# The position bias of a neighbourhood attention: one run of floats per partition and head, read by TensorE as overlapping rows

**Profiler page.** How to read it: one execution, slowest core, us unless ns; L and a number is a source line. 1 busy time by engine, 2 the same in 40 slices (tenths; PEclk the granted TensorE clock), 3 DMA queues, 4 the chain that set the end, 5 groups by cost and what they waited for, 6 DMA issues and landing times.

```text
span 907.1 us, 16911 instructions
## 1 busy us (share of the span) xinstructions
PE 816.7 (90%) x6384; PEld 771.2 (85%) x6384; DVE 615.3 (68%) x872; ACT 422.7 (47%) x664; POOL 108.1 (12%) x119
## 2 busy tenths in 40 slices
PE   3499998943798999999997999999998999999996
PEld 2399996633697999999997999996787999999995
DVE  3965777799856888965447766568735766666444
ACT  4344364320435666655334454545244566666332
POOL 0200117167010000000001100032000000000000
PEclk9799996555898999999998999996579899999999
DMA  9999985310363898855553998762415466665511
GB/s 360 336 223 318 327 290 170 96 45 1 123 178 90 249 275 271 251 187 210 190 186 96 322 314 279 263 209 70 123 41 139 127 180 179 181 183 185 216 46 47
DMA packets 165390, 171.83 MB, mean 189 GB/s; under 512 B 11546, under 2 KB 147683, under 8 KB 164323
## 3 DMA queue, kind: packets, MB, share of 16 engines
q1 hardware_dynamic: 156707, 139.79, 49.7%
q0 software_dynamic: 8640, 31.46, 9.9%
HBM read 170.18 MB, written 1.05 MB: 189 GB/s over the span
## 4 chain that ended last, share of the span: by engine, by line
PE 79%; DVE 13%; DMA 3%; ACT 2%; issue 1%; SPq 1%; DVEq 0%; POOLq 0%; ACTq 0%
PE acc L1066 51%; PE big L1066 13%; PE aux L1194 2%; DVE mod_acc L782 2%; DMA ada_raw<-in_ada_w 2%; PE big L1217 2%; PE aux L1118 1%; PE big L1328 1%; PE acc L1222 1%; DVE gq_l L281 1%; DVE w_lo L712 1%; DVE gk_l L281 1%; PE acc L1340 1%; DVE ze L287 1%; DMA w_raw<-in_even_w_in 1%
## 5 line engine op out<-in xcount | busy, mean ns | idle before, releaser
L1066 PE MATMUL acc<-h_hi,w_hi 128*128 128x256 f32 x1248 | 360.0, 288 | 16.3 <-DVE h_lo L762 14.8
L1066 PE MATMUL acc<-h_lo,w_hi 128*128 128x256 f32 x1248 | 357.0, 286 | 0.0
L1066 PE MATMUL acc<-h_hi,w_lo 128*128 128x256 f32 x1248 | 356.7, 286 | 0.0
L712 DVE TENSOR_TENSOR w_lo<-w_raw,w_hi 128x1024 fp32r<-128x1024 f32 x220 | 263.2, 1221 | 112.4 <-ACT w_hi L482 112.2
L482 ACT ACTIVATE w_hi<-w_raw 128x1024 fp32r<-128x1024 f32 x220 | 224.3, 1049 | 105.3 <-PE big L1066 62.5
L1066 PEld LDWEIGHTS acc<-h_hi,w_hi 128*128 128x128 f32 x1248 | 243.4, 195 | 18.5 <-issue 16.4
L1066 PEld LDWEIGHTS acc<-h_lo,w_hi 128*128 128x128 f32 x1248 | 243.4, 195 | 0.6 <-issue 0.5
L1066 PEld LDWEIGHTS acc<-h_hi,w_lo 128*128 128x128 f32 x1248 | 243.3, 195 | 0.0
L722 DVE SCALAR_TENSOR_TENSOR mod_acc<-ada_raw,cact,mod_acc 128x1024 f32<-128x1024 f32 x80 | 103.6, 1298 | 23.5 <-DMA ada_raw<-in_ada_w 23.3
L1066 PE MATMUL big<-hid_hi,w_hi 128*128 (+1 forms) x352 | 97.3, 276 | 0.0
L1066 PE MATMUL big<-hid_lo,w_hi 128*128 (+1 forms) x352 | 97.3, 276 | 0.0
(11 more groups left out here) (186 smaller groups left out, 960.4 us busy)
## 6 DMA issues: line engine op xcount, KB each, us to landing
w_raw<-in_ffn_w_up SPq DMA_DIRECT2D x88, 512.0 KB, 5.0
ada_raw<-in_ada_w POOLq DMA_DIRECT2D x60, 512.0 KB, 5.3
w_raw<-in_ffn_w_down SPq DMA_DIRECT2D x44, 512.0 KB, 3.9
w_raw<-in_odd_w_in SPq DMA_DIRECT2D x40, 512.0 KB, 4.5
w_raw<-in_even_w_in SPq DMA_DIRECT2D x32, 512.0 KB, 8.8
ada_raw<-in_ada_w SPq DMA_DIRECT2D x20, 512.0 KB, 3.8
ada_first<-in_ada_w SPq DMA_DIRECT2D x5, 1024.0 KB, 8.2
w_raw<-in_even_w_out SPq DMA_DIRECT2D x8, 512.0 KB, 5.3
```

The costliest lines, as they stand in the source:

```text
L712: dve.tensor_tensor(w_lo[:, n % SPLIT, part], w_raw[:, n % RAW, part], w_hi[:, n % SPLIT, part].bitcast(F32), ALU.subtract).then_inc(s_lo, 1)
L1066: ins = pe.matmul(dst, lhsT, rhs, start=start and n == 0, stop=stop and n == 2, skip_group_check=True)
```

**Old kernel.**

| what | us |
|---|---|
| time, median of 3 (lowest to highest) | 915.97 (915.16 to 916.63) |
| profiled execution: time of its span | 907.1 |
| TensorE, VectorE, ScalarE busy in the span | 816.7, 615.3, 422.7 |
| the 16 bias transfers: issued on SyncE | 48.96 to 56.03 (8) and 57.28 to 68.92 (8) |
| one bias transfer, 96 KB, from issue to landing (median) | 7.3 |
| half a unit of weights, 512 KB, from issue to landing, 40 to 90 us (median) | 9.2 |
| DMA traffic 55 to 60, 65 to 70, 70 to 75, 75 to 80 us | 195, 211, 220, 361 GB/s |

**Computes.**

```python
rpb_col = rpb[:, :, col_idx - col[:, None] + NA_KC - 1]       # rpb is (8 heads, 15, 31)
def row_block(args):
    ...
    bias = rpb_col[:, rs + jnp.arange(kr) - r + NA_KR - 1]
    s = jnp.einsum('bchd,bicjhd->bhcij', q_row, k_win) * scale + jnp.transpose(bias, (0, 2, 1, 3))[None]
    p = jax.nn.softmax(s.reshape(B, H, GRID_W, kr * NA_KC), axis=-1).reshape(s.shape)
...
z = h @ even_w_in[e]                                          # 256x1024 @ 1024x4096
```

**Change tried.** The 16 transfers become two, one for each half of the partitions. Each brings for every partition and head one run of 5 * 31 + 64 = 219 floats, in place of six rows of 64 that overlap in the table. TensorE's moving operand is then a view with a stride of 31 floats between rows, so that the six rows overlap in SBUF. A matmul now covers one head (384 columns) instead of 512 columns, so there are eight in place of six; VectorE's additions go with them, and four stand after unit 9 and four after unit 11 (before: four and two).

```diff
-        nflip = at("nflip", [P, NA_HEADS, 6, GRID_W], F32, arena + 56 * K)
+        RPB_RUN = 5 * (2 * NA_KC - 1) + GRID_W
+        nflip = at("nflip", [P, NA_HEADS, 224], F32, arena + 56 * K)
...
-                for h in range(NA_HEADS):
-                    src = bass.AP(na_rpb.tensor, na_rpb.offset + first + h * (2 * NA_KR - 1) * rpb_rows,
-                                  [[1, GRID_W], [rpb_rows, 6], [1, GRID_W]])
-                    sp.dma_start(nflip[rr * GRID_W:(rr + 1) * GRID_W, h], src).then_inc(s_bias, 16)
+                src = bass.AP(na_rpb.tensor, na_rpb.offset + first,
+                              [[1, GRID_W], [(2 * NA_KR - 1) * rpb_rows, NA_HEADS], [1, RPB_RUN]])
+                sp.dma_start(nflip[rr * GRID_W:(rr + 1) * GRID_W, :, 0:RPB_RUN], src).then_inc(s_bias, 16)
                 project(even_w_in[0], EI, 7 + rr, skip=6 + rr)
...
-                    act.wait_ge(bias_kept, 6)
+                    act.wait_ge(bias_kept, NA_HEADS)
...
-                    mask = consts[:, C_NAT:C_NAT + GRID_W].unsqueeze(1).to_broadcast([P, 8, GRID_W])
-                    dve.tensor_tensor(nbias[:].rearrange("p h e c -> p (h e) c")[:, 8 * b:8 * b + 8, :],
-                                      big[:, b % 4, :].rearrange("p (e c) -> p e c", c=GRID_W), mask,
+                    mask = consts[:, C_NAT:C_NAT + GRID_W].unsqueeze(1).to_broadcast([P, 6, GRID_W])
+                    dve.tensor_tensor(nbias[:, b], big[:, b % 4, 0:6 * GRID_W].rearrange("p (e c) -> p e c", c=GRID_W), mask,
                                       ALU.add).then_inc(bias_kept, 1)
...
-            keep_bias(4, 6)
+            keep_bias(4, NA_HEADS)
...
-                    pe.matmul(big[:, b % 4, :], consts[:, C_FLIP:C_FLIP + P],
-                              nflip[:].rearrange("p h e c -> p (h e c)")[:, b * 512:(b + 1) * 512], start=True,
+                    run = nflip[:, b, :]
+                    windows = bass.AP(run.tensor, run.offset, [run.ap[0], [2 * NA_KC - 1, 6], [1, GRID_W]])
+                    pe.matmul(big[:, b % 4, 0:6 * GRID_W], consts[:, C_FLIP:C_FLIP + P], windows, start=True,
                               stop=True).then_inc(bias_turned, 1)
...
-            pe.wait_ge(s_bias, 16 * 2 * NA_HEADS)
+            pe.wait_ge(s_bias, 16 * 2)
             turn_bias(0, 4)
             units(EI, EI + 10, 2, feature_major, z_evicted, 0)
-            turn_bias(4, 6)
+            turn_bias(4, NA_HEADS)
```

**Estimate beforehand.** The prediction took TensorE to bound the kernel where the change acts: 915.97 us, less 0.8 us of idle time ahead of unit 7, plus 0.3 us of waiting ahead of unit 14, gives about 915.5 us, range 913.7 to 916.9.

**After the run.** Run time stayed within half a per cent, down by 0.3%.

| | time, us (lowest to highest) | executions |
|---|---|---|
| before | 914.44 (911.37 to 917.07) | 19 |
| changed | 911.50 (909.73 to 914.60) | 19 |

The ratio is 0.997, with a 95% interval of 0.9959 to 0.9982: the change saves 0.18% to 0.41%, 1.6 to 3.7 us. The first three executions of the kernel before had a median of 915.97 us; over 19 it is 914.44.

The account below looks back on a forecast made before the run.

Parts of the forecast that it names:

- the 0.8 us ahead of unit 7: First projection: TensorE's idle time before unit 7, busy 4.20 of 5.00 us, was all that could be won, 0.8 us.
- SyncE's issuing: Ahead of unit 7's load: SyncE's 19 us of issuing transfers were claimed not to be themselves on the path.
- The landing: Unit 7's weights, slowed to 9.75 us by small packets in the queue, were to land some 4 us sooner.
- The 0.3 us to be given back ahead of unit 14: Longer VectorE additions use up 0.3 us of slack before unit 14; about 0.3 us return as a wait.
- the 0.6 us that was forecast: VectorE after unit 11: four smaller additions at 0.48 us each, about 1.9 us instead of 1.28 for two.
- the limit: Where the change acts, TensorE works through the projection's units almost without a gap and bounds the time.
- the bias matmuls: On TensorE: sixteen of 384 columns take about the same 5.2 us as twelve of 512; nothing won or lost.
- The way to the other side: TensorE reads overlapping rows at half rate, bias matmuls take 5.2 us more, about 920.5 us; slower by over 0.2%: chance 0.08.

**Why the prediction was wrong.**

The forecast was no measurable change, 915.5 us within 913.7 to 916.9; measured were 911.5 us against 914.44, 0.3% faster (ratio 0.9959 to 0.9982).

**The main cause.** The old transfers fetched rows of 64 floats, 6144 packets of 256 bytes, and with them the sixteen DMA engines were full until past 100 us. The changed kernel is faster because those packets are gone: with runs of 219 floats brought in by 16 transfers, as many as before, the kernel took 911.38 us (ratio 0.9981, 0.9962 to 1.0000), as the changed kernel did, while the four series that kept the 6144 packets and changed only their order or the grouping of the work behind them took 914.8 to 916.0 us (1.0012 to 1.0018, each interval with 1 in it). The profiles show about 6 us less work for all sixteen DMA engines. Weights and the tiles of `mod_acc` then come earlier, and in the three traces without those packets TensorE loses no time ahead of unit 7, ahead of unit 14 or to a late tile in attention. Two things stay open. The new runs are also 0.68 MB shorter in all, about 1.9 us of the 6 by an estimate from the 361 GB/s of 75 to 80 us. And no run had the packets gone and unit 7's load still late.

**The step that failed.** The prediction bounded the gain by the idle time of TensorE in one trace: only the 0.8 us ahead of unit 7 could be won, since TensorE worked on without a break behind it. That took one execution's gap for the whole of what the late data cost; measured were 2.7 us by the ratio (1.6 to 3.7). Where the data are late is not always where TensorE waits. In a second trace of the kernel before there was no gap ahead of unit 7, since a low clock (0.52 in 40 to 45 us) had delayed TensorE, but a wait of 0.76 us for a tile in attention. From unit 0's start to attention's first matmul on the values the two traces of before took 106.16 and 107.27 us, the two of the changed kernel 104.88 and 105.04. These differences of 1.1 to 2.4 us are the most that the traces can show of the 2.2 to 2.7 us that the two series of ratios give, and in the second trace the low clock has a part in them. What is left was not located. Some of it goes with TensorE's clock, whose mean was 0.8996 in 31 executions of the changed kernel and 0.8988 in the 87 of the kernel before for which it is on record: a straight line through these executions gives about 0.5 us for each 0.001, and at the same clock the changed kernel would be some 1.6 us faster (an estimate). Why the clock differed is not shown. The least slack stood in the trace: VectorE's subtraction for unit 14 ended 0.05 us before TensorE began the unit, and three kernels that kept the packets wait right there, by 0.56, 0.93 and 1.43 us.

**SyncE's issuing was on the path; the prediction held that it was not.** It took the step before the load for VectorE's freeing of a buffer at 69.09 us. But unit 7's buffer is that of unit 3, whose subtraction had ended at 57.56 us (kernel before):

```profile
55.20 2.36 DVE L712 TENSOR_TENSOR w_lo<-w_raw,w_hi 128x1024 fp32r<-128x1024 f32 x2 [3.11 <-ACT w_hi L482]
```

SyncE issues in order and came to unit 7's load at 68.96 us only because eight bias transfers had taken it 11.64 us; in the changed kernel it sat waiting for that buffer, and issued the load at 57.51 us. The lateness was real, 11.4 us. Undone alone it brought nothing: with the load moved ahead of the transfers, the gap ahead of unit 7 went, 0.56 us of idle came ahead of unit 14, and the kernel took 915.11 us (1.0016, 0.9994 to 1.0039).

**The landing came 11 us sooner, not some 4.** The prediction put it down to packets in the queue that slow the load. From issue to landing, though, the second half of unit 7's weights took 10.5 us in the changed kernel and 9.75 us before: all that it won it won by its earlier issue.

**The 0.3 us to be given back ahead of unit 14 did not come.** The four additions are longer than the two were, by about the 0.6 us that was forecast (1.94 us, before 1.28), and the slack there was 0.05 us and not 0.3. But in the changed kernel the additions begin 3.4 us earlier, at 121.64 us in place of 125.07, so nothing waits on them. What they cost where they come late is not shown: TensorE idled 0.93 us there when the four additions were fed by the old transfers, and 0.56 and 1.43 us in kernels with the two old additions.

**The size of the gap was too small as well.** From one matmul's start to the next it was 1.08 us ahead of unit 7, against 0.12 us in the run of the unit, and the first matmul behind it took 0.1 us more: 1.06 us, not 0.8. The projection ended 1.27 us earlier in the first pair of traces.

**Right were** the limit (TensorE, in order, with almost no gap) and the bias matmuls, 5.16 us before and after. TensorE reads the overlapping rows at full rate: 484 ns for 384 columns, and 486 ns where the same matmuls read separate rows. The way to the other side, half the rate and 920.5 us, did not occur. That the small packets are what mattered held too, but not by the way that was given, a slower landing of unit 7's load; in that part it was luck.

**The starting point** was 915.97 us from three executions; 19 put it at 914.44. That moved the predicted time up by 1.5 us, and as much of the miss in microseconds is due to it.

On the packets, the Trainium skill (DMA: Bandwidth & Descriptors, "Why small descriptors are slow (HBM only)") states a fixed cost of about three cycles per packet, 27% at 256 bytes. The traces agree in direction: with the old transfers in the queue the rate was 211 to 220 GB/s in 65 to 75 us and 361 GB/s right behind. That fall, about 40%, is larger than the page's figure, and the measurement decides; but the size of the packets alone doesn't make it, as the kernel with 16 transfers of 876-byte runs also moved only 207 GB/s in 60 to 65 us.

**What to carry to other kernels.**

Count the packets of a small strided load, and not only its bytes or its transfers: here, where the DMA engines were full, 6144 packets of 256 bytes (1.6 MB) kept weights and tiles late, on two queues, for some 50 us. A wait in one trace is where late data happened to surface, not the bound of what they cost: look also for engines that arrive at a meeting point with less than a microsecond to spare, and for a second trace. What stands just before a DMA issue in the chain of waits need not be what held it: look at what the issuing queue did until then. Here moving a load ahead of the crowd only moved the wait; taking the crowd away removed it.

**What the runs showed of the hardware.**

- The time to issue a transfer on SyncE is not fixed: median 0.82 us and up to 2.96 us for transfers of 384 packets, 0.60 us and up to 1.10 us for 64 packets, 0.67 us for the two that bring 512 runs each.
- Executions of one kernel differ by 5 to 12 us within a series (910.0 to 917.5 us for the kernel before, over 35), and the clock granted to TensorE goes with it: the changed kernel took 909.7 to 910.5 us in the four executions with a mean clock of 0.903, and 913.7 us in the two with 0.895. Where the clock is low differs from one execution to the next, as in 40 to 45 us (0.52 in one trace of the kernel before, 1.00 in another). The Trainium skill (TensorE: Matmul & The Clock Gate, "What's actually happening") says that the gate's window runs freely and doesn't start anew with a kernel, which agrees with that. In the first pair of traces the changed kernel was 1.35 us ahead at 146 us and 0.9 us behind at the end, with the same work slower in single later stretches (32 matmuls on `mod_acc` from 669.16 us took 4.34 us, against 3.68 before, from 667.88).
